# Converting the streamed weights to bf16 at their first use instead of ahead of the first stage

**Profile.** The page is one execution under the profiler, slowest core; times in us unless marked ns, Lnnn a source line. Parts: engine busy times, 40 slices in busy tenths (PEclk is TensorE's granted clock), DMA queues, the critical chain, the costliest instruction groups (busy, mean ns, idle before and its releaser), DMA issues.

```text
span 8466.8 us, 91615 instructions; the slowest of 8 cores (8409.3 to 8466.8 us)
## 1 busy us (share of the span) xinstructions
PE 6719.6 (79%) x27824; PEld 2516.9 (30%) x28376; DVE 2605.9 (31%) x4703; ACT 3302.7 (39%) x5529; POOL 297.2 (4%) x460
## 2 busy tenths in 40 slices
PE   4555536666988896989889689999996999999997
PEld 2222212223432233332223333222233332222223
DVE  3434424443125532123332212222222122222121
ACT  2433424444125521135552123555531235555550
POOL 0000000000000000000000000000000000000000
PEclk9777778787988897999999799999997999999998
DMA  9999993224321134321223432211233321221123
GB/s 152 146 147 157 145 150 82 78 70 127 143 98 52 50 113 142 125 95 61 63 65 118 143 115 96 64 56 59 70 107 140 127 100 59 59 63 58 55 70 139
DMA packets 405431, 838.19 MB, mean 99 GB/s; under 512 B 23064, under 2 KB 260248, under 8 KB 346840
## 3 DMA queue, kind: packets, MB, share of 16 engines
q0 software_dynamic: 228288, 475.03, 23.7%
q1 hardware_dynamic: 176672, 357.27, 15.3%
HBM read 854.24 MB, written 182.45 MB: 122 GB/s over the span
## 4 chain that ended last, share of the span: by engine, by line
PE 50%; DVE 10%; ACT 6%; issue 5%; DMA 4%; DVEq 1%; ACTq 0%; SPq 0%; another core or an unknown queue 0%; POOLq 0%
PE ps L206 50%; DVE s_Pt L234 5%; DVE s_tmpm L229 4%; ACT L218 2%; ACT s_f L218 2%; DMA s_xt<-xown 2%; ACT s_sqb L218 1%; DMA s_wb<-wsc_gc 1%; DMA s_wb<-wsc_w_o_b 1%; DMA s_wb<-wsc_gmem 1%; ACT s_Pt L218 1%; DVEq L185 1%; DVE s_xt L234 1%; ACT s_junk L218 0%; ACT s_hT L218 0%
## 5 line engine op out<-in xcount | busy, mean ns | idle before, releaser
L218 ACT ACTIVATE s_Pt<-ps 128x512 bf16<-128x512 f32 x2592 | 1534.9, 597 | 1339.8 <-PE ps L206 1300.2
L206 PE MATMUL ps<-s_hT,s_wb 128*128 128x512 bf16 (+1 forms) x7378 | 1688.9, 379 | 31.2 <-DMA s_wb<-wsc_gmem 10.7
L206 PE MATMUL ps<-s_Pt,s_cm 128*128 128x512 bf16 x2592 | 1029.2, 398 | 26.6 <-issue 15.3
L206 PE MATMUL ps<-s_Qr,s_kropeT 64*128 64x512 bf16 x2560 | 1029.8, 402 | 20.3 <-issue 7.3
L206 PE MATMUL ps<-s_Pt,s_Vc 128*128 128x512 bf16 x2456 | 992.5, 404 | 63.2 <-DVE s_Pt L234 56.1
L206 PEld LDWEIGHTS ps<-s_hT,s_wb 128*128 128x128 bf16 x7552 | 736.1, 98 | 919.7 <-issue 65.3
L206 PE MATMUL ps<-s_sqb,s_cm 128*128 128x512 bf16 (+2 forms) x503 | 218.4, 438 | 992.2 <-ACT s_sqb L218 989.0
L234 DVE TENSOR_TENSOR s_Pt<-s_Pt,s_tmpm 128x512 bf16<-128x512 bf16 x1024 | 435.5, 425 | 1817.8 <-ACT s_Pt L218 1707.3
L206 PE MATMUL ps<-s_Qn,s_Kc 128*128 128x512 bf16 x2445 | 972.1, 398 | 0.9 <-DVE s_tm L240 0.2
L218 ACT ACTIVATE s_f<-ps 128x512 f32<-128x512 f32 (+2 forms) x584 | 323.7, 570 | 1660.6 <-PE ps L206 1659.6
L218 ACT ACT_TABLE_LOAD x213 | 273.3, 1283 | 1049.8 <-DVE s_cosT L240 685.6
(11 more groups left out here) (129 smaller groups left out, 5422.5 us busy)
## 6 DMA issues: line engine op xcount, KB each, us to landing
s_Kc<-K_all SPq DMA_DIRECT2D x320, 256.0 KB, 2.7
s_Vc<-V_all SPq DMA_DIRECT2D x320, 256.0 KB, 2.7
s_xt<-xall SPq DMA_DIRECT2D x64, 1024.0 KB, 13.0
s_wb<-wsc_conv POOLq DMA_DIRECT2D x64, 1024.0 KB, 5.1
K_all<-s_Kst SPq DMA_DIRECT2D x16, 2048.0 KB, 21.8
V_all<-s_Vst SPq DMA_DIRECT2D x16, 2048.0 KB, 36.9
s_xt<-xown SPq DMA_DIRECT2D x32, 1024.0 KB, 6.7
s_wb<-wsc_gc POOLq DMA_DIRECT2D x32, 1024.0 KB, 5.1
```

Source lines behind the costliest of these rows:

```text
L206: self.add("pe", lambda e: e.matmul(o, l, r, start=start, stop=stop), [lhsT, rhs], [out])
L218: self.add("act", lambda e: e.activation(out=o, in_=i, func=func, bias=bi, scale=sc, accum_out=ac), rd, [out, accum])
```

**Old kernel.**

- times of three runs: 8,473.1, 8,620.08, 8,835.5 us (median 8,620.08)
- the profiled execution's own time: 8,468.52 us
- its span on the slowest core (6): 8,466.8 us (cores 8,409.3 to 8,466.8)
- granted TensorE clock, mean of the core: 0.894
- TensorE matmul / VectorE / ScalarE busy: 79% / 31% / 39%
- DMA: 838.19 MB, 99 GB/s; GpSimd's queue 475.03 MB, SyncE's 357.27 MB
- HBM read / written: 854.24 / 182.45 MB
- chain of waits, share of the span: TensorE 50%, VectorE 10%, ScalarE 6%, DMA 4%

**Reference program.**

```python
h = rms_norm(x, norm_g[l])
proj = h @ w_in[l]                      # 2048 x 15424
(c_gate, b_gate, u, conv_z, c_q, c_kv, k_rope_raw, mla_z,
 mem_q, mem_z, g_conv, g_mla, g_mem) = jnp.split(proj, split_at, axis=-1)
conv_y = b_gate * causal_depthwise_conv(c_gate * u, conv_w[l])
o_conv = (conv_y * jax.nn.silu(conv_z)) @ w_conv_out[l]
mla_y = mla_attention(c_q, c_kv, k_rope_raw, cos, sin, ...)      # block-causal, 16 heads
o_mla = (mla_y * jax.nn.silu(mla_z)) @ w_mla_out[l]
mem_y = memory_attention(mem_q, mem, mem_norm_g[l], w_mem_kv[l], ...)
o_mem = (mem_y * jax.nn.silu(mem_z)) @ w_mem_out[l]
merged = (jax.nn.sigmoid(g_conv) * o_conv + jax.nn.sigmoid(g_mla) * o_mla
          + jax.nn.sigmoid(g_mem) * o_mem)
x = x + merged @ w_o[l]
```

**Patch.** The conversions of the first stage are dropped. In the second stage, `wcols` loads a chunk on its first use straight from the f32 weight with a converting DMA, and then stores the bf16 chunk from SBUF to the scratch tensor (`memkv` is used once and isn't stored). Up to two such stores are held back; an older one is issued behind the load that follows, or ahead of a load that goes into its buffer. Later uses load from the scratch tensor, as before. All of it is on the GpSimd queue.

```diff
-            wconv_sem = Buf(None, "wconv")
-            for nm_, sd in streams.items():
-                for j in range(sd["nch"]):
-                    cw_ = min(sd["ncol"], sd["width"] - j * sd["ncol"])
-                    dst = sd["scr"][j].rearrange("p (k c) -> p k c", c=sd["ncol"])[:, :, 0:cw_]
-                    P.dma("pool", View(None, dst),
-                          wview(sd["wap"], streams_r0.get(nm_, 0), sd["nk"], sd["c0"] + j * sd["ncol"], cw_),
-                          sem_buf=wconv_sem)
...
+            wconv = set()
+            wpend = []
+            scrbuf = {}
+            def scr_buf(name, j):
+                if (name, j) not in scrbuf:
+                    b_ = Buf(streams[name]["scr"][j], "scr_%s_%d" % (name, j))
+                    b_.dram = True
+                    scrbuf[(name, j)] = b_
+                return scrbuf[(name, j)]
...
+            def issue_wb(ent):
+                name, j, bi = ent
+                sbv, scv, _ = chunk_views(name, j, wbufs[bi])
+                P.dma("pool", scv, sbv, sem_buf=wbufs[bi])
+            def flush_wb():
+                while wpend:
+                    issue_wb(wpend.pop(0))
             def wcols(name, c0, need=128):
...
                     hit = min(range(3), key=lambda i: wlru[i])
+                    for ent in list(wpend):
+                        if ent[2] == hit:
+                            wpend.remove(ent)
+                            issue_wb(ent)
                     wb = wbufs[hit]
-                    cw_ = min(ncol, sd["width"] - j * ncol)
-                    if cw_ == ncol:
-                        P.dma("pool", View(wb, wb.t[:, 0:nk * ncol]), View(None, sd["scr"][j]))
+                    sbv, scv, cw_ = chunk_views(name, j, wb)
+                    if (name, j) in wconv:
+                        for ent in list(wpend):
+                            if ent[0] == name and ent[1] == j:
+                                wpend.remove(ent)
+                                issue_wb(ent)
+                        P.dma("pool", sbv, scv)
                     else:
...
+                        dst3 = View(wb, wb.t[:, 0:nk * ncol].rearrange("p (k c) -> p k c", c=ncol)[:, :, 0:cw_])
+                        P.dma("pool", dst3, wview(sd["wap"], streams_r0.get(name, 0), nk, sd["c0"] + j * ncol, cw_))
+                        wconv.add((name, j))
+                        if name != "memkv":
+                            wpend.append((name, j, hit))
+                        while len(wpend) > 2:
+                            issue_wb(wpend.pop(0))
                     wmeta[hit] = (name, j)
...
                     P.dma("sp", View(None, outd[r0:r0 + 128, :]), xr.v())
+                flush_wb()
             P.wait_all_dma("sp")
```

More of the change, by code:

```diff
@@ L632, in build_nc, with chunk_views @@
             wstate = {"t": 1}
+            wconv = set()
[7 more added lines that the diff above has]
+                return scrbuf[(name, j)]
+            def chunk_views(name, j, wb):
+                sd = streams[name]
+                nk, ncol = sd["nk"], sd["ncol"]
+                cw_ = min(ncol, sd["width"] - j * ncol)
+                sb_ = scr_buf(name, j)
+                if cw_ == ncol:
+                    return View(wb, wb.t[:, 0:nk * ncol]), View(sb_, sd["scr"][j]), cw_
+                return (View(wb, wb.t[:, 0:nk * ncol].rearrange("p (k c) -> p k c", c=ncol)[:, :, 0:cw_]),
+                        View(sb_, sd["scr"][j].rearrange("p (k c) -> p k c", c=ncol)[:, :, 0:cw_]), cw_)
+            def issue_wb(ent):
[5 more added lines that the diff above has]
+                    issue_wb(wpend.pop(0))
             def wcols(name, c0, need=128):
@@ L644, in wcols @@
                     hit = min(range(3), key=lambda i: wlru[i])
+                    for ent in list(wpend):
+                        if ent[2] == hit:
+                            wpend.remove(ent)
+                            issue_wb(ent)
                     wb = wbufs[hit]
-                    cw_ = min(ncol, sd["width"] - j * ncol)
-                    if cw_ == ncol:
-                        P.dma("pool", View(wb, wb.t[:, 0:nk * ncol]), View(None, sd["scr"][j]))
-                    else:
-                        P.dma("pool", View(wb, wb.t[:, 0:nk * ncol].rearrange("p (k c) -> p k c", c=ncol)[:, :, 0:cw_]),
-                              View(None, sd["scr"][j].rearrange("p (k c) -> p k c", c=ncol)[:, :, 0:cw_]))
+                    sbv, scv, cw_ = chunk_views(name, j, wb)
[5 more added lines that the diff above has]
+                        P.dma("pool", sbv, scv)
+                    else:
+                        dst3 = View(wb, wb.t[:, 0:nk * ncol].rearrange("p (k c) -> p k c", c=ncol)[:, :, 0:cw_])
[5 more added lines that the diff above has]
+                            issue_wb(wpend.pop(0))
                     wmeta[hit] = (name, j)
```

**After the run.** The edit cost 1.9% of the run time.

Ten runs of the changed kernel had a median of 9,163.11 us (8,608.73 to 9,337.74), ten of the kernel before 8,640.89 us (8,440.31 to 8,954.67). Both medians hold runs in which some cores ran at a lower granted clock than the others; the ratios, and the times given for the experiments, leave such runs out, and lengths of stretches are compared on cores 4 to 7, whose clock was undisturbed in every profiled execution. The ratio is 1.019, 95% interval 1.0151 to 1.023: slower by 1.5 to 2.3%, so whether it is more than 2% stays open. The profiled execution of the changed kernel has a span of 8,639.5 us on core 4, its slowest.

What follows compares the result with a forecast made beforehand. The first stage was taken as slowed by full DMA engines, segment 0 after the change by converting loads and stores following one by one. From 8,468 us, minus 250, plus 370, gave about 8,590 us, range 8,390 to 8,760.

Steps and rivals of the forecast that it cites:

- The first stage: First stage without conversions: nine segment steps fall from 131 to 104 us, 245 us gained, perhaps 255 with the start.
- Segment 0, the sum: Second stage's first segment: 1,060 against 740 us for its chunks, 320 us lost, plus 50 us at the hand-over between phases.
- hand-overs between phases: Second stage's first segment: 50 us lost at the hand-over between phases, on top of 320 us lost on chunks.
- the step that failed: Segment 0's projections: a converting load and a store take 11 to 12 us per chunk against TensorE's 9.
- the engines' time above TensorE's pace: Segment 0's stored chunks: converting load 8 to 9.3 us plus store about 2.8 us, 11 to 12 against TensorE's 9.
- the order: GpSimd queue: load n+3 waits for store n behind load n+2; some 2 us latency makes 13 to 15 us per chunk.
- My prices: DMA engine time in the sum: converting 9.3 us per MB, loads of ready chunks 2.8 us per MB.
- The other side: Segment 0: converting load takes only 6 us, some 50 us lost, total about 8,270 us, 2.3% faster; chance of faster 0.10.
- The base: Whole kernel before the change: the profiled 8,468 us from which the sum starts.

**Why the prediction came out as it did.**

**The cause of the outcome.** The change took the conversion out of the first stage, which became 256 us shorter, and put it into segment 0, the first of the second stage's four segments, which became 380 us longer; the memory keys and values just ahead of it took 15 us more. In segment 0 TensorE waited 318 us for weight chunks where it had waited 14. Three things made these waits, shown by kernels that each change one of them. First, converting loads without any store, on the three buffers, cost 170 us, and 16 us with a fourth buffer: a chunk now takes longer from issue to landing than three buffers give it. Secondly, the store's place behind the next load: with one store held back instead of two 122 us came back, and likewise when the stores went to SyncE's queue. Thirdly, the stores' own transfers: 89 us are left of the 380, and a kernel with the stores out of the way took 93 us more in segment 0 than one without stores. Cut another way, the changed kernel with four buffers lost 190 us and not 380, with the DMA engines full (share 1.02 and 0.96); that all of the 190 us are traffic is argued from the share and not shown. The kernel before was never run with four buffers, so these 190 us and the 16 us may be some 18 us too low. The two ways of cutting overlap and are not to be added.

**The first stage.** I forecast that steps of 131 us from one of its 16 segments to the next fall to 104 us, and that this gives 245 to 255 us. On the core that I had read (6) they fell to 101 us and its first stage became 299 us shorter; on core 4 they fell to 105 us and gave 199 us; the mean of cores 4 to 7 is 256 us. The kernel with no stores at all, every load converting, ended its first stage 242 us earlier. To read the steps behind the last conversion was right; the match of the mean is closer than the spread between cores.

**Segment 0, the sum.** I forecast 370 us, of which 50 at the hand-overs between phases; it was 380, or 396 with the memory keys and values, which my sum had counted in. The size came out within 7%, but by luck, as its terms were wrong in both directions.

**Segment 0, the step that failed.** I forecast that the store of chunk n stands behind the load of n+2, that the load of n+3 waits for it, and that loads follow one by one. The trace of the changed kernel shows that pattern (loads issued 13 to 20 us apart, right after such a store landed), and its term, some 2 us for each of 74 chunks, 150 us, is near the 122 us measured. A store of 1 MB landed in 15.9 us behind a load and in 6.9 us on SyncE's queue. This agrees with the Trainium skill, "DMA: Bandwidth & Descriptors", section "Two DMAs through the same engine are not ordered", which says that descriptors of one queue of one engine start in order. The step that failed is the other one: I set the engines' time for a chunk beside TensorE's 9 us, charged what lay above 9, and put at nothing the time from issue to landing that the buffers have to cover. By that count a converting load with no store, 8.2 us of the engines, costs nothing; it cost 170 us, and 16 with a fourth buffer. And by that count the engines' time above TensorE's pace was worth 170 us (11.3 us less 9, 74 times), where the stores' transfers were worth 89 to 93. The 170 us left out were made up for by some 80 us too much there, some 30 too much on the order, and the 50 at the hand-overs, for which no measured part stands. A ready chunk landed in 5 us, a converted one in a median of 10 to 13, and the loads went out only as TensorE released one of three buffers: 3 us apart, then nothing for 19 us, at a DMA share of 0.72. The Trainium skill, "Perfetto Trace Analysis", section "Optimization Strategy", names this reading: a gap that repeats on the engine that should be saturated can mean that there is no room for the next tile. The trace bears it out here: TensorE waited 136 us for chunks in that segment with three buffers and 16 us with four.

**A slip in the sum.** My prices were per MB and I used them per chunk; a chunk is 1.05 MB. The 9.3 and 2.8 us are 9.8 and 2.9 us per chunk. Measured, a converting load took 8.2 us and, by an estimate, a store 3.7 us, 11.9 together, within my 11 to 12.

**The clock.** I had priced TensorE's work as unchanged. Its busy time in core 4's segment 0 rose from 1,024 to 1,100 us for as many matmuls, with the granted clock of the projections down from 0.91 and 0.98 to 0.80 and 0.82, in stretches in which it waited for chunks. That is 76 of that core's 393 us, and my sum had no term for it. No run shows how much of it would have been waiting for chunks at the higher clock.

**The other side.** I gave as strongest way to a faster kernel a converting load of 6 us, and 8,270 us. The load took 8.2 us a chunk, and the loss of 170 us at a DMA share of 0.72 shows that a load shorter than TensorE's pace doesn't by itself save the time. What a load of 6 us would cost no run shows.

**The predicted time.** I forecast 8,590 us (8,390 to 8,760), "no change or slightly slower", from one profiled execution of 8,468 us. The ratio came out at 1.019, and the profiled execution of the changed kernel took 8,641 us; but the median of its ten runs was 9,163 us, outside the range. The base was the term mis-sized here: 8,468 us was the low end of what I had, since the three times of before had a median of 8,620 us and reached 8,836, and the ten runs of the changed kernel spread from 8,609 to 9,338 us. Neither my sum nor the range had a term for that spread, and why the changed kernel's median lies so high in it is open. With 0.45 each for "within 2%" and "slower", the chances fitted an interval of 1.5 to 2.3% that holds the 2%.

**What to carry to other kernels.**

When a load is made longer, compare its time from issue to landing with the time ahead of its use at which the buffers let it be issued, not only its engine time with the consumer's pace: here a load of 8.2 us of engine time beside 9 us of matmuls cost 170 us per segment with three buffers and 16 with four. A write-back put behind the next load in the same queue waits for that load as well before its buffer is free; issued one load earlier or on another queue it gave back 122 us here. And work taken out of a stage is to be priced twice: by that stage's steps with and without it (256 us here) and by what it makes the next stage wait (380 us).

**What the runs showed of the hardware.**

- Stores moved from GpSimd's queue to SyncE's landed in 6.9 us instead of 15.9 us beside the same loads, and segment 0 became 122 us shorter. The Trainium skill, "DMA: Bandwidth & Descriptors", section "Issuing engines are not separate DMA queues", says that DMAs of different issuing engines run on the same 16 DMA engines, and that concurrent issue saves only sequencer time. The bytes on the two queues together were indeed the same here (823.9 MB); but the stores landed earlier and segment 0 became shorter, so here the saving was not the sequencer's time alone, and the measurement decides.
- A load that converts f32 to bf16 took 7.8 us of all engines per MB written without stores beside it, where the conversion from DRAM to DRAM beside the first stage's traffic took 9.3 us per MB, and a load of ready chunks 2.8 us per MB.
- The granted clock of the projections of segment 0 was 0.80 and 0.82 where TensorE waited 318 us for chunks, and 0.90 and 1.00 in the run with converting loads, no stores and four buffers, where it waited 16 us.
